# Weighted sums of two attention steps in one run, alternating between the two halves of TensorE's columns

## The diff under test

`values` is now called for a pair of steps, at every second step: at even N it handles steps N - 2 and N - 1, at odd N nothing. The 9 products of the pair are numbered through, and product m goes to half `m % 2`: left (partitions 0 to 63) and right (64 to 127) in turn, whatever block it belongs to. So both halves hold a part of both blocks' sums, in columns of their own, and the parts are added when they are stored. The pairs use the columns of bank 6 in turn (0 to 255, 256 to 511). ACT copies the right half's parts to `oT` (`store_right`, new), and DVE adds the left half's parts to that (`store_o`). In pairs with block 0 the single product of block 0 lies in the left half alone; there ACT copies and DVE adds one block, and DVE copies the other. `wt` holds a whole pair (9 blocks) in each of two buffers, of which the second now lies in the scratch region behind `keep`, or behind `ncum` in layer 1. `values(p)` waits for the store of pair p - 1, and a copy into `wt` for the sums of the pair two earlier.

```diff
-            wt = [at(f"wt{j}_{l}", [P, SEQ], R2 + 2 * TILE + j * SEQ * 4) for j in range(2)]
+            wt = [at(f"wt0_{l}", [P, PAIR_COLS], R2 + 2 * TILE), tile("wt1", [P, PAIR_COLS], end=W)]
...
-            o_ps = [psum[side * HALF:(side + 1) * HALF, 6, :] for side in range(2)]
+            o_ps = [[psum[side * HALF:(side + 1) * HALF, 6, 2 * j * P:2 * (j + 1) * P] for side in range(2)] for j in range(2)]
...
+            def output(p, side):
+
+                h, i0, i1 = head_of(2 * p), block_of(2 * p), block_of(2 * p + 1)
+                out = oT[half(h), h // 2, 0:SEQ].rearrange("p (b n) -> p b n", n=P)
+                sums = o_ps[p % 2][side].rearrange("p (e n) -> p e n", e=2)
+                return (out[:, i1:i1 + 1, :], sums[:, 1:2, :]) if i0 == 0 else (out[:, i0:i1 + 1:i1 - i0, :], sums)
...
-                    def values(N):
-                        h, i = head_of(N), block_of(N)
-                        for g in of_step[N]:
-                            wait_copied(pe, g)
-                        side = i // 4
-                        if h >= 1 and N % ST < 2:
-                            pe.wait_ge(s_o, stored(h - 1, side))
+                    def values(p):
+
+                        h = head_of(2 * p)
+                        for N in (2 * p, 2 * p + 1):
+                            for g in of_step[N]:
+                                wait_copied(pe, g)
+                        if p >= 1:
+                            pe.wait_ge(s_o, p)
                         kv = slice(h // HG * HALF, (h // HG + 1) * HALF)
-                        for j in range(i + 1):
-                            last = nc.tensor.matmul(o_ps[side][:, i % 4 * P:(i % 4 + 1) * P], tokv[:, j, kv],
-                                                    wt[N % 2][:, j * P:(j + 1) * P], start=(j == 0), stop=(j == i))
+                        products = [(e, j) for e in range(2) for j in range(block_of(2 * p + e) + 1)]
+                        for m, (e, j) in enumerate(products):
+                            last = nc.tensor.matmul(o_ps[p % 2][m % 2][:, e * P:(e + 1) * P], tokv[:, j, kv],
+                                                    wt[p % 2][:, wt_columns(2 * p + e, j, j + 1)], start=(m < 2), stop=True,
+                                                    skip_group_check=True)
                         last.then_inc(s_pv, 1)
...
+                        if N >= 2 and N % 2 == 0:
+                            values(N // 2 - 1)
                         if N >= 1:
-                            values(N - 1)
...
+                    def store_o(p):
+
+                        out, left = output(p, 0)
+                        dve.wait_ge(s_right, p + 1)
+                        ins = nc.vector.tensor_tensor(out, left, out, ALU.add)
+                        if block_of(2 * p) == 0:
+                            ins = nc.vector.tensor_scalar(oT[half(head_of(2 * p)), head_of(2 * p) // 2, 0:P], o_ps[p % 2][0][:, 0:P], **MULT1)
+                        ins.then_inc(s_o, 1)
...
-                        if N >= 1 and (N - 1) % ST >= ST - 2:
-                            store_o(N - 1)
+                        if N >= 3 and N % 2 == 1:
+                            store_o((N - 3) // 2)
...
+                    def store_right(p):
+                        out, right = output(p, 1)
+                        act.wait_ge(s_pv, p + 1)
+                        nc.scalar.activation(out, right, ACT.Copy).then_inc(s_right, 1)
...
                     for N in range(STEPS):
+                        if N >= 3 and N % 2 == 1:
+                            store_right((N - 3) // 2)
                         copy_turned(N)
```

More of the change, by code:

```diff
@@ L1067, in trunk_program @@
         ROWS = 4
+        PAIRS = STEPS // 2
+        PAIR_COLS = (ST + 1) * P
         PB = 3
@@ L1188, in blocks_of, with wt_columns @@
                 return j0, min(j0 + 4, block_of(N) + 1)
-            def stored(h, side):
-                return 2 * h + side + 1
+            def wt_columns(N, j0, j1):
+                first = block_of(N - 1) + 1 if N % 2 else 0
+                return slice((first + j0) * P, (first + j1) * P)
+            def output(p, side):
[3 more added lines that the diff above has]
+                return (out[:, i1:i1 + 1, :], sums[:, 1:2, :]) if i0 == 0 else (out[:, i0:i1 + 1:i1 - i0, :], sums)
             def heads_prepared_at(N):
@@ L1562, in _ @@
                             softmax_piece(N)
+                    store_o(PAIRS - 1)
                     store_samples()
@@ L1606, in copy_turned @@
                                 j0, j1 = blocks_of(N, g)
-                                if N >= 2:
-                                    act.wait_ge(s_pv, N - 1)
+                                if N >= 4:
+                                    act.wait_ge(s_pv, N // 2 - 1)
                                 act.wait_ge(s_t, g + 1)
-                                nc.scalar.activation(wt[N % 2][:, j0 * P:j1 * P], t_ps[g % TB][:, 0:(j1 - j0) * P], ACT.Copy)\
+                                nc.scalar.activation(wt[N // 2 % 2][:, wt_columns(N, j0, j1)], t_ps[g % TB][:, 0:(j1 - j0) * P], ACT.Copy)\
                                     .then_inc(s_ta, 1)
+                    def store_right(p):
+                        out, right = output(p, 1)
+                        act.wait_ge(s_pv, p + 1)
+                        nc.scalar.activation(out, right, ACT.Copy).then_inc(s_right, 1)
                     def copy_keys(u):
@@ L1663, in _ @@
                             weigh()
+                    store_right(PAIRS - 1)
                 @block.gpsimd
```

14 lines of the change are left out of this document (5 added, 9 removed).

## The program it belongs to

```python
def stick_breaking_attention(q, k, v, q_off):
    ...
        z = jnp.einsum('bqngd,bsnd->bngqs', qg, k, preferred_element_type=jnp.float32) * scale
        past = key_pos[None, :] < pos[:, None]
        log_keep = jnp.where(past, jax.nn.log_sigmoid(-z), 0.0)
        log_between = lax.cumsum(log_keep, axis=z.ndim - 1, reverse=True) - log_keep
        w = jnp.where(past, jnp.exp(jax.nn.log_sigmoid(z) + log_between), 0.0)
        o = jnp.einsum('bngqs,bsnd->bqngd', w.astype(v.dtype), v)
```

## Where the time went without the edit

| | |
|---|---|
| median of 3 runs | 3202.53 us (3201.16 to 3210.64) |
| profiled execution | 3201.7 us, span 3199.7 us |
| PE busy | 3002.5 us, 94% of the span |
| PE weight loads busy | 2870.9 us, 90% |
| DVE, ACT, POOL busy | 44%, 28%, 28% |
| mean granted TensorE clock | 0.962 |
| attention of layer 0 | 199.7 to 743.5 us |
| attention of layer 1 | 1785.0 to 2267.8 us |
| passes of the weighted sums (L1267) | 2304, busy 319.2 us |

### One profiled run, no edit

The page is one execution under the profiler, slowest core; times in us unless marked ns, Lnnn a source line. Parts: engine busy times, 40 slices in busy tenths (PEclk is TensorE's granted clock), DMA queues, the critical chain, the costliest instruction groups (busy, mean ns, idle before and its releaser), DMA issues. The chain is left out here.

```text
span 3199.7 us, 50554 instructions
## 1 busy us (share of the span) xinstructions
PE 3002.5 (94%) x19894; PEld 2870.9 (90%) x19894; DVE 1401.9 (44%) x1823; ACT 901.0 (28%) x1229; POOL 888.6 (28%) x415
## 2 busy tenths in 40 slices
PE   6989997998999999999999899899899999999994
PEld 5978886888999999999989789788899999999994
DVE  5144445554434334334361444655443433343435
ACT  3035554443211111111230354433321121111111
POOL 2112222332122322222311244445312222222220
PEclk8989897999999999999999899999999999999997
DMA  2112211221111111111101233133111111111111
GB/s 99 55 54 65 65 41 47 83 84 53 40 40 53 47 51 47 39 39 53 54 31 48 82 102 94 56 110 106 57 40 40 40 53 53 53 39 39 40 39 53
DMA packets 177557, 182.75 MB, mean 57 GB/s; under 512 B 31927, under 2 KB 167569, under 8 KB 177334
## 3 DMA queue, kind: packets, MB, share of 16 engines
q1 hardware_dynamic: 175086, 172.14, 17.5%
q10 hardware_dynamic: 2304, 8.39, 0.8%
HBM read 171.67 MB, written 8.99 MB: 56 GB/s over the span
## 5 line engine op out<-in xcount | busy, mean ns | idle before, releaser
L334 PE MATMUL psum<-x_hi,w_hi 128*128 128x344 f32 x2688 | 578.1, 324 | 4.2 <-issue 2.7
L334 PE MATMUL psum<-x_lo,w_hi 128*128 128x344 f32 x2688 | 571.9, 321 | 0.0
L334 PE MATMUL psum<-x_hi,w_lo 128*128 128x344 f32 x2688 | 569.0, 320 | 0.0
L334 PEld LDWEIGHTS psum<-x_hi,w_hi 128*128 128x128 f32 x2688 | 451.7, 189 | 7.5 <-issue 4.7
L334 PEld LDWEIGHTS psum<-x_lo,w_hi 128*128 128x128 f32 x2688 | 456.2, 190 | 0.0
L334 PEld LDWEIGHTS psum<-x_hi,w_lo 128*128 128x128 f32 x2688 | 449.6, 188 | 0.0
L867 DVE TENSOR_TENSOR xT<-psum,xT 128x1032 f32<-128x1032 f32 x176 | 217.0, 1233 | 287.2 <-PE psum L334 287.2
L713 POOL TENSOR_TENSOR w_lo<-raw,w_hi 128x2048 fp32r<-128x2048 f32 x44 | 203.3, 4621 | 419.9 <-ACT w_hi L709 419.9
L1267 PE MATMUL psum<-wt,tokv 128*64 128x128 f32 x2304 | 319.2, 286 | 0.0
L1671 POOL TENSOR_SCALAR rows<-rows,stat 128x128 f32<-128x128 f32 (+7 forms) x128 | 220.5, 1726 | 309.8 <-DVE stat L1420 309.7
L854 POOL TENSOR_TENSOR act_lo<-gate,act_hi 128x1032 fp32r<-128x1032 f32 x44 | 106.3, 2415 | 717.5 <-ACT act_hi L825 717.5
(11 more groups left out here) (202 smaller groups left out, 4410.8 us busy)
## 6 DMA issues: line engine op xcount, KB each, us to landing
kpage<-in_cache_k_dram SPq DMA_DIRECT2D x256, 128.0 KB, 2.0
vpage<-in_cache_v_dram SPq DMA_DIRECT2D x256, 128.0 KB, 2.0
raw<-in_ffn_w_a_dram SPq DMA_DIRECT2D x22, 1024.0 KB
raw<-in_ffn_w_b_dram SPq DMA_DIRECT2D x22, 1024.0 KB
raw<-in_ffn_w_down_dram SPq DMA_DIRECT2D x22, 1024.0 KB
raw<-in_w_qkv_dram SPq DMA_DIRECT2D x10, 1024.0 KB, 4.8
ncum<-ncum_scratch ACTq DMA_DIRECT2D x16, 512.0 KB, 4.0
raw<-in_w_o_dram SPq DMA_DIRECT2D x6, 1024.0 KB, 4.9
```

Source lines behind the costliest of these rows:

```text
L334: last = nc.tensor.matmul(out[:, c, 0:NG], w[:, k, cols], r(k)[:, c * NG:(c + 1) * NG], start=(k == 0 and part == 0), stop=(k == kt - 1 an ...
```

## Measured

The edit saved 1.5% of the run time.

The changed kernel takes 3154.45 us (median of 4 runs, 3146.95 to 3158.79) against 3203.92 us for the kernel before in the same runs: a ratio of 0.985, 95% interval 0.983 to 0.987. It is 49 us faster, where 100 were forecast. Its profiled execution took 3154.3 us with a span of 3152.4 us, against 3201.7 and 3199.7.

The account below looks back on a forecast made before the run. PE was taken as the bound, busy 964.7 of the two attention stages' 1026.6 us. Pairs -135, boundaries +19, POOL +7, ends +1, clock +8 gave -100 us from 3202.5: 3102 us, range 3065 to 3160.

Parts of the forecast that it names:

- The price of a pair: Weighted sums in both attention layers: overlapping halves cut a pair from 2.55 to 1.49 us, 135 us saved over 128 pairs.
- nothing overlaps: Rival: PE takes one pass at a time in the sums; 23 us saved there, 3186 us in all; chance 0.19.
- half of it: Rival: a load can't hide behind a pass in the other half; 79 us saved on pairs, 3141 in all; chance 0.13.
- each change of half drains: Rival: within a pair, each change of half drains PE for 0.09 us; 3270 us in all; chance 0.13.
- The wait at layer 0's boundaries: At layer 0's head boundaries PE's wait for DVE's scan grows by 1.29 us; 15 boundaries, 19 us lost.
- Stores: Storing the halves: some 14 us more DVE and 45 us more ACT work, no one waits; 19 us if the cover goes.
- The cover: DVE stores a pair about 0.7 to 1.1 us after the scan, while PE's scores take about 1 us, so PE doesn't wait.
- POOL in layer 1: At layer 1's 1024-key step PE waits 0.8 us for POOL in half the heads, 0.1 in the others; 7 us lost.
- The clock: Longer waits at layer 0's 15 boundaries lengthen the time at 1.2 GHz; 8 us lost, between nothing and 50.
- The 6.6 us a head: Time at 1.2 GHz per head in layer 0 before the change, from 53 us over eight heads; doubling costs 3.3 a head.

Follow-up runs that it names:

- a4: The changed kernel with all 9 products of a pair in the left half, so that nothing can overlap; 3175 us.
- a2: The changed kernel with the next head's queries prepared one step later on ACT and DVE in both layers; 3242 us.
- b4: The kernel before with DVE's part of the next head's queries issued twice in layer 0, lengthening the boundary wait; 3248 us.
- a8: The changed kernel with, in layer 0, the two pairs that follow the boundary's wait kept in one half; 3150 us.
- a3: The changed kernel with the next head's queries prepared one step later in layer 0 alone, on DVE behind the addition of the halves; 3076 us.
- a7: The changed kernel with ACT's part of the next head's queries moved ahead of the step's sigmoids in layer 0, DVE's order unchanged; 3087 us.
- a6: The changed kernel with all products of a pair in one half and DVE's part of the queries issued twice in layer 0; 3205 us.
- a9: The changed kernel with, in layer 0, a single pair in the middle of each head kept in one half; 3171 us.
- a1: The changed kernel with each pair's products issued as 5 left, then 4 right, instead of alternating; 3173 us.

## Review

### Why the prediction was off

- **The price of a pair: right.** 1.44 us against 1.49 (the run itself 1.31 against 1.25), over 128 pairs 142 us gained where 135 were forecast. (The 1.25 is a slip: the gaps of the prediction's own sum and a last pass of 0.273 make 1.30.) The rivals "nothing overlaps", "half of it" and "each change of half drains" are out: a pair would take 2.36, 1.93 or 3.1 us.

The first and the last of these could have been ruled out from the trace of before. The prediction says that no row of it shows the two halves back to back, but the last two steps of each layer do, where nothing stands between their sums:

```profile
741.52 2.02 PE L1267 MATMUL psum<-wt,tokv 128*64 128x128 f32 x18
```

These are 8 passes in one half, then 10 in the other, in 2.02 us where a4 takes 2.18, and two of them start only 5 ns apart. Layer 1 ends in the same way.
- **The wait at layer 0's boundaries: right.** 2.61 us against 2.53, and 2.34 in the first half where 1.00 stood; 15 times 1.35 is 20 us against 19.
- **Stores: right.** 2.0 us of waiting in all. The cover is thin, though: a2 took it away and paid 36 us in layer 0 and 39 in layer 1.
- **POOL in layer 1: right in place, a little small.** In the second half the wait at the 1024-key step is 0.64 us (0.8 forecast), and all of them together grew by 10 us (7 forecast).
- **Missing: the key pages.** 9 us of waiting for SP's transfers in the first half of layer 1. The prediction looked at POOL, ACT and DVE as what could be late next in layer 1, and not at SP's own pace, which the trace of before showed already.
- **The clock: the step that failed.** It stood in the sum with 8 us, its dear end at 50. The rest of the account: 44 us came off the two stages; 142 less 46 of added idle time (24 and 22) would have been 96; so 52 us are left for the clock, 35 in layer 0 and 17 in layer 1. That is a remainder and not a measurement, but the clock bounds it: 86 and 34 us more at 1.2 GHz, of which half is lost while PE works, make 60 at most. Three parts of the term were wrong:
  - *That doubling the wait at worst doubles the stretch at 1.2 GHz.* This fails already with the work of before: b4 has twice its wait, and stretches of up to 17.1 us behind the boundaries of the second half in place of 3.4. Its layer 0 is 38 us longer, 18 of that more idle time, which leaves 20 for the clock. The 6.6 us a head were a mean, too: 3.4 us behind each of five regular boundaries, and longer stretches around waits of 12.0, 6.4 and 3.0 us at the start of that half.
  - *That the stretch depends on the wait alone.* a8 has the changed kernel's wait and 115 us instead of 191. The work behind the wait counts as well, and that work the change itself had altered. The earlier trace rows have the clock behind the work of before only.
  - *That only layer 0's 15 boundaries count.* Layer 1, which in the second half had waits of up to 1.3 us at full clock, stood in the term with nothing and has 34 us more at 1.2 GHz. Which of its waits brings them no run shows.

With 52 instead of 8 at the clock, 9 for the key pages and 142 instead of 135 at the pairs, the prediction's sum gives -135 - 7 + 20 + 10 + 9 + 1 + 52 = -50 us, the 49 that were measured; the other terms moved by 1 to 3 us. The sum closes because the clock's 52 are what was left over; that the clock takes time of this size is shown by b4 and by a3, which takes 81 us off layer 0, 29 of them idle time. The time measured lies at the dear end of the forecast's own range (3065 to 3160), which had the stores' 19 us in it, and they did not come.

What is shown for layer 0: the wait is needed for most of the low time (a3 and a7 without it, 64 and 77 us), and with the same wait the low time falls from 191 to 115 us when the first two pairs behind it don't overlap (a8 against the changed kernel). What stays open: in the first half of layer 0 the same overlapping sums behind waits of 2.34 us brought only 14 us more; b4, without overlap and at 2.49 us of waiting, has 157 us where a6 has 109 at 3.00, so the order and length of the runs behind a wait count in a way that these runs don't separate. Layer 1 has 92 us in a3's profiled execution and 49 in a7's; 37.5 of the 92 are one stretch that no wait precedes (shown below), and so it is in a9. a3's profiled execution was also the longest of its five runs (3089 us, the others 3072 to 3079). So a wait is not the only thing that can lower the clock, and what the runs show of waits is shown for layer 0.

### What to carry to other kernels

When PE gets faster, price the waits that it uncovers at the clock that follows them, not only at their own length: here, beside 46 us of added waiting, some 52 us more went to the clock. That price can be measured before the change, by lengthening the wait in the old kernel as b4 does. If a wait can't be shortened, look at what runs right behind it; if it can, do that first, since the same change was worth 49 us with the wait and 88 without. And follow each queue that feeds the faster engine, transfers too, to its own pace before calling it hidden. And look for the rare place, the end of a loop for instance, where the old trace already has the two kinds of work back to back.

### What the runs showed of the hardware

Two runs of passes on different column halves overlap in part even where the program has all of one half first: in a1 the first right pass starts at 712 ns, ahead of left passes that start at 815, 924 and 1033 ns and stand before it in the program (which pass is which is worked out from the pace of 109 ns within a half, see there). Alternating, they overlap fully: in the changed kernel the first right pass starts 7 ns after the first left one, and 18 passes take the 1.31 us of 10. The weights of both are hidden at the pace of 109 ns, though both use the same rows.

The Trainium skill, TensorE: Matmul & The Clock Gate, Part 3 (The mechanism), has matmuls start strictly in program order, and loads overlap running matmuls only where the row groups differ, or, in another sentence of it, when they go to a background weight buffer. For matmuls of 64 columns in different halves the starts of a1 disagree with the first, and the 1.31 us of 18 passes with the row groups; whether such a buffer was at work no run shows.

The granted clock can stay at 1.2 GHz for many microseconds in which PE shows no idle time at all: the first three stretches behind the wait at 645.97 us, shown above, have 5.00 of 5.00 us busy at 0.50. Behind other boundaries of the second half of that layer, with the same work, it returns after 14 us or after 27, and in the first half, behind waits of 2.34 us, after 3.4 to 10.2.

It can also fall where PE has not waited at all. In a8's layer 0 the last wait ends at 579.57 us, the clock comes back at 583.2 and falls again at 600.2, with no idle time of PE in between; in a3's layer 1 it falls at 2088.1 us in the same way, for 37.5 us. The stretch ahead of each fall and the one behind it, a8 and then a3:

```profile
583.20:600.20 17.00, 17.00 (x152) 16.08 (x150) 11.14 (x14) 8.12 (x18) 6.51 (x5) 1.00 0.30 81
600.20:617.30 17.10, 17.10 (x81) 15.45 (x81) 7.63 (x8) 6.63 (x10) 3.08 (x4) 0.50 0.26 75
```

```profile
2080.30:2088.10 7.80, 7.80 (x74) 7.38 (x74) 4.38 (x15) 4.39 (x10) 4.83 (x3) 1.00 0.36 104
2088.10:2125.60 37.50, 37.50 (x192) 34.45 (x192) 13.26 (x42) 10.21 (x23) 13.76 (x8) 0.50 0.27 82
```

What PE did just ahead of the fall is the same in both, and ahead of a9's of 37.5 us and one of 3.4 in the changed kernel's layer 1 (2167.2 us): the sums of a pair in 1.31 us, 8 sample products, a turn and short scores, then 16 sample products of 8 columns in a row. No run changes the sample products or their place, so whether they lower the clock, and share in the long stretches of the second halves, is open.
